# Second block: sums, norms and modulations by tile and by pieces of two feature blocks

### Which function is being tuned?

```python
def rmsnorm_2(x, g, eps=NORM_EPS):
    xf = x.astype(jnp.float32)
    y = xf * lax.rsqrt(jnp.mean(xf * xf, axis=-1, keepdims=True) + eps)
    return (y * g.astype(jnp.float32)).astype(x.dtype)
def sq_relu_mlp(h, w1, w2):
    return jnp.square(jax.nn.relu(h @ w1)) @ w2
...
    for li in range(DEPTH):
        ...
        hl = rmsnorm_2(xl, norm1_g[li]) * (1.0 + mod_l[1]) + mod_l[0]
        hc = rmsnorm_2(xc, norm1_g[li]) * (1.0 + mod_c[1]) + mod_c[0]
        ...
        xl = xl + mod_l[2] * ol
        hl = rmsnorm_2(xl, norm2_g[li]) * (1.0 + mod_l[4]) + mod_l[3]
        xl = xl + mod_l[5] * sq_relu_mlp(hl, mlp_w1[li], mlp_w2[li])
        if not last:
            xc = xc + mod_c[2] * oc
            hc = rmsnorm_2(xc, norm2_g[li]) * (1.0 + mod_c[4]) + mod_c[3]
            xc = xc + mod_c[5] * sq_relu_mlp(hc, mlp_w1[li], mlp_w2[li])
    return rmsnorm_2(xl, norm_f_g)
```

### What does the change do?

The gating and adding of a tile becomes a function (arrive) that modulated_input calls tile by tile, in turn with that tile's squares. The output product of the hybrid mixer tells its last unit by tile, and its second half is gated and added by tile. In the last chunk of layer 0's second MLP product the last tile's last two units are multiplied together at the end. One tile in gap A and two in gap B are normed on ScalarE. Modulation and splitting go by pieces of two feature blocks (four pieces a pair: ScalarE modulates pieces 0 and 1, VectorE 2 and 3), and the first products wait piece by piece. In gap C the gate is multiplied ahead of the passage, into banks 6 and 7. Left out below are the new semaphores, the lines of the old modulation and splitting, and the returns of the renamed gated_rows (add_gated_rows with its loop body as arrive).

```diff
@@ -502,13 +504,15 @@
             g.wait_ge(self.taken_by_vector, n)
     def gemm_token_major(self, tiles, count, source, width, take_scalar, take_vector, after_scalar=False,
-                         more=False, hold=None, tiles_made=None):
+                         more=False, hold=None, tiles_made=None, by_rows=False):
         per_unit = KD // UNITS
         waits = list(tiles_made or ())
+        units_left = itertools.count(count * UNITS - 1, -1)
         def product(banks, u, hi, lo, pe):
+            last_unit = next(units_left) == 0
             for n, t in enumerate(tiles):
                 if waits:
                     pe.wait_ge(*waits.pop(0))
@@ -517,38 +521,48 @@
                     last = self.three_products(pe, self.ps[:, banks + n, 0:width], self.x_hi[:, k, tokens],
                                                self.x_lo[:, k, tokens], hi[:, j, :], lo[:, j, :],
                                                k == 0, k == KD - 1)
+                if by_rows and last_unit and n < len(tiles) - 1:
+                    last.then_inc(self.rows_multiplied, 1)
             return last
         self.gemm(count, lambda i, u: source(i)[:, u * per_unit:(u + 1) * per_unit, :], (per_unit, width), product,
                   take_scalar, take_vector, after_scalar, more=more, hold=hold, tiles_made=tiles_made)
+        if by_rows:
+            self.rows_counted += len(tiles) - 1
+            ready = [(self.rows_multiplied, self.rows_counted - len(tiles) + 2 + n) for n in range(len(tiles) - 1)]
+            return ready + [(self.multiplied, self.chunks * UNITS + 2)]
     def gemm_feature_major(self, tokens, count, source, take_scalar, take_vector, after_scalar=False,
-                           finish=None, more=False, hold=None):
+                           finish=None, more=False, hold=None, parts_made=None):
+        waits = list(parts_made or ())
         def product(banks, u, hi, lo, pe):
             at = u * tokens
             first = SEQ if self.pair_ahead and u < 2 else 0
             out = self.ps[:, banks + at // BANK, at % BANK + first:at % BANK + tokens]
             for k in range(KD):
+                if waits and k % 2 == 0:
+                    pe.wait_ge(*waits.pop(0))
                 last = self.three_products(pe, out, hi[:, k, :], lo[:, k, :], self.x_hi[:, k, first:tokens],
                                            self.x_lo[:, k, first:tokens], k == 0, k == KD - 1)
             return last
-        self.gemm(count, source, (KD, P), product, take_scalar, take_vector, after_scalar, finish, more, hold)
+        self.gemm(count, source, (KD, P), product, take_scalar, take_vector, after_scalar, finish, more, hold,
+                  parts_made)
     def first_pair_times(self, made):
...
-        m0, g0 = self.chunks * UNITS, self.taken
+        m0, g0, waits = self.chunks * UNITS, self.taken, list(made)
         @self.block.tensor
         def _(pe):
-            for semaphore, value in made:
-                pe.wait_ge(semaphore, value)
             pe.wait_ge(self.taken_by_scalar, g0)
             pe.wait_ge(self.taken_by_vector, g0)
             for u in range(2):
                 pe.wait_ge(self.lo_made, m0 + u + 1 + UNITS)
                 hi, lo = self.unit(self.w_hi[:, u, :], (KD, P)), self.unit(self.w_lo[:, u, :], (KD, P))
                 for k in range(KD):
+                    if waits and k % 2 == 0:
+                        pe.wait_ge(*waits.pop(0))
                     self.three_products(self.nc.tensor, self.ps[:, u, 0:SEQ], hi[:, k, :], lo[:, k, :],
                                         self.x_hi[:, k, 0:SEQ], self.x_lo[:, k, 0:SEQ], k == 0, k == KD - 1)
         self.pair_ahead = True
@@ -590,25 +604,31 @@
             def multiply(chunk, first, last_chunk, halves):
                 for u in range(UNITS):
                     pe.wait_ge(self.lo_made, chunk * UNITS + (m0 + u + 1 + UNITS))
-                    order = list(enumerate(tiles))
+                    order = [(n, t, u) for n, t in enumerate(tiles)]
+                    if last_chunk and halves and len(tiles) == ROWS and u >= 2:
+                        order = order[0:3] if u == 2 else [(n, t, u) for n, t in enumerate(tiles[0:3])] + [
+                            (3, tiles[3], 2), (3, tiles[3], 3)]
                     if left and first and u == 0:
                         pe.wait_ge(self.taken_by_scalar, done - 1)
                         if flipped:
                             order = order[len(order) // 2:] + order[:len(order) // 2]
-                    for n, t in order:
+                    for n, t, part in order:
                         if left and first and u == 0 and n == (0 if flipped else len(order) // 2):
                             pe.wait_ge(self.taken_by_scalar, done)
                         tokens = slice(t * P, (t + 1) * P)
                         for half in (range(2) if halves else (u % 2,)):
                             columns = slice(half * BANK, (half + 1) * BANK) if halves else slice(0, BANK)
                             last = self.three_products(
-                                nc.tensor, self.ps[:, 2 * n + half, :], self.staged[:, u % 2, 0, tokens],
-                                self.staged[:, u % 2, 1, tokens], self.w_hi[:, u % 2, columns],
-                                self.w_lo[:, u % 2, columns], first and u == 0,
-                                last_chunk and (u == UNITS - 1 or (not halves and u >= 2)))
-                        if last_chunk and u == UNITS - 1 and n < len(tiles) - 1:
+                                nc.tensor, self.ps[:, 2 * n + half, :], self.staged[:, part % 2, 0, tokens],
+                                self.staged[:, part % 2, 1, tokens], self.w_hi[:, part % 2, columns],
+                                self.w_lo[:, part % 2, columns], first and u == 0,
+                                last_chunk and (part == UNITS - 1 or (not halves and u >= 2)))
+                        if last_chunk and part == UNITS - 1 and n < len(tiles) - 1:
                             last.then_inc(self.rows_multiplied, 1)
-                    last.then_inc(self.multiplied, 1)
+                        if part < u:
+                            last.then_inc(self.multiplied, 1)
+                    if order[-1][2] == u and (len(order) != 3):
+                        last.then_inc(self.multiplied, 1)
             multiply(0, True, False, True)
             with pe.Fori(0, middle) as i:
                 multiply(i + 1, False, False, True)
@@ -2629,7 +2649,7 @@
         pe.wait_ge(c.steps_done, n)
-def modulated_input(c, layer, which, tiles, y, hi, lo, stream=None):
+def modulated_input(c, layer, which, tiles, y, hi, lo, arrive=None, by_scalar=0, stream=None):
     chains, ps = c.rows_chains[:tiles], c.ps
     ss = cols(c.small, 0, ROWS)
@@ -2639,7 +2659,8 @@
     def pair_bank(p, k):
         return ps[:, 4 * p + k // 2, k % 2 * SEQ:(k % 2 + 1) * SEQ]
-    def squared(t, ch):
+    def squared(t):
+        ch = chains[t]
         @ch.block.scalar
         def _(s):
@@ -2649,13 +2670,19 @@
         ch.steps += 1
         root_of_mean(c, ch, ss[:, t:t + 1])
-    def normed(t, ch):
+    def normed(t, on_scalar):
+        ch = chains[t]
         reciprocal_of(c, ch, ss[:, t:t + 1])
-        @ch.block.vector
-        def _(v):
-            v.wait_ge(ch.steps_done, ch.steps)
-            v.tensor_scalar(y[:, t, :], xs[t], ss[:, t:t + 1], None, ALU.mult).then_inc(ch.steps_done, 1)
+        if on_scalar:
+            @ch.block.scalar
+            def _(s):
+                s.wait_ge(ch.steps_done, ch.steps)
+                s.activation(y[:, t, :], xs[t], ACT.Copy, scale=ss[:, t:t + 1]).then_inc(ch.steps_done, 1)
+        else:
+            @ch.block.vector
+            def _(v):
+                v.wait_ge(ch.steps_done, ch.steps)
+                v.tensor_scalar(y[:, t, :], xs[t], ss[:, t:t + 1], None, ALU.mult).then_inc(ch.steps_done, 1)
         ch.steps += 1
         @ch.block.tensor
@@ -2673,68 +2700,89 @@
     def column(x, p, k):
         return x[:, k, p:p + 1]
...
+    def modulated(p, j, turned):
+        piece, y_p = c.pieces[p][j], features(p)
+        if j < 2:
+            @c.block.scalar
+            def _(s):
+                for semaphore, value in turned:
+                    s.wait_ge(semaphore, value)
+                for k in (2 * j, 2 * j + 1):
+                    last = s.activation(y_p[:, k, :], pair_bank(p, k), ACT.Identity, bias=column(shift, p, k),
+                                        scale=column(scale, p, k))
+                last.then_inc(piece.steps_done, 1)
+        else:
+            @c.block.vector
+            def _(v):
+                for semaphore, value in turned:
+                    v.wait_ge(semaphore, value)
+                for k in (2 * j, 2 * j + 1):
+                    last = v.tensor_scalar(y_p[:, k, :], pair_bank(p, k), column(scale, p, k), column(shift, p, k),
+                                           ALU.mult, ALU.add)
```

(142 more changed lines are left out.)

### What did one profiled run look like?

The page is one execution under the profiler, slowest core; times in us unless marked ns, Lnnn a source line. Parts: engine busy times, 40 slices in busy tenths (PEclk is TensorE's granted clock), DMA queues, the critical chain, the costliest instruction groups (busy, mean ns, idle before and its releaser), DMA issues.

```text
span 3368.2 us, 53752 instructions
## 1 busy us (share of the span) xinstructions
PE 3128.6 (93%) x22240; PEld 2703.7 (80%) x22240; DVE 2073.4 (62%) x2928; ACT 1428.0 (42%) x2018; POOL 265.9 (8%) x327
## 2 busy tenths in 40 slices
PE   8999999898999999989998898978999989898898
PEld 8987887897987788789776788867888768787796
DVE  6876645687876564567655676754333367577555
ACT  5455454545545444454544332323222244413444
POOL 2000000000000000000100122211000001033000
PEclk9999999999999999999999899968999989988999
DMA  9965545786975564578742000012333233501454
GB/s 266 284 190 163 166 149 176 216 272 208 274 243 162 148 182 150 181 233 270 219 140 75 2 9 3 3 45 67 98 94 98 66 88 88 150 1 32 144 179 139
DMA packets 457725, 477.58 MB, mean 142 GB/s; under 512 B 18592, under 2 KB 348512, under 8 KB 457504
## 3 DMA queue, kind: packets, MB, share of 16 engines
q1 hardware_dynamic: 435968, 398.71, 39.9%
q0 software_dynamic: 21536, 75.72, 6.7%
HBM read 473.32 MB, written 1.05 MB: 141 GB/s over the span
## 4 chain that ended last, share of the span: by engine, by line
PE 74%; DVE 15%; ACT 5%; issue 4%; DMA 1%; POOL 0%; DVEq 0%; SPq 0%; ACTq 0%
PE banks L360 20%; PE banks L362 20%; PE banks L361 20%; DVE weights_lo L346 2%; ACT weights_hi L338 1%; PE banks L4872 1%; PE banks L1396 1%; PE banks L4106 1%; DVE arena L4518 1%; PE banks L4130 1%; DVE third_weights_split L346 1%; PE banks L4246 1%; DVE arena L1542 1%; PE banks L4200 1%; DVE first_input_split L1407 1%
## 5 line engine op out<-in xcount | busy, mean ns | idle before, releaser
L346 DVE TENSOR_TENSOR weights_lo<-raw_weights,weights_hi 128x1024 fp32r<-128x1024 f32 (+3 forms) x436 | 513.7, 1180 | 381.9 <-ACT weights_hi L338 348.6
L338 ACT ACTIVATE weights_hi<-raw_weights 128x1024 fp32r<-128x1024 f32 (+3 forms) x436 | 445.0, 1023 | 582.5 <-PE banks L362 556.2
L311 DVE TENSOR_TENSOR weights_lo<-raw_weights,weights_hi 128x1024 fp32r<-128x1024 f32 x152 | 186.6, 1229 | 367.0 <-ACT weights_hi L304 183.5
L360 PE MATMUL banks<-first_input_split,weights_hi 128*128 128x256 f32 (+1 forms) x1204 | 343.4, 285 | 11.1 <-DVE first_input_split L1407 4.8
L362 PE MATMUL banks<-first_input_split,weights_lo 128*128 128x256 f32 (+1 forms) x1204 | 341.1, 283 | 0.0
L361 PE MATMUL banks<-first_input_split,weights_hi 128*128 128x256 f32 (+1 forms) x1204 | 339.0, 282 | 0.0
L304 ACT ACTIVATE weights_hi<-raw_weights 128x1024 fp32r<-128x1024 f32 x152 | 160.8, 1059 | 405.7 <-PE banks L362 391.3
L346 DVE TENSOR_TENSOR third_weights_split<-raw_weights,third_weights_split 128x1024 fp32r<-128x1024 f32 (+1 forms) x192 | 229.6, 1196 | 149.6 <-ACT third_weights_split L338 127.6
L338 ACT ACTIVATE third_weights_split<-raw_weights 128x1024 fp32r<-128x1024 f32 (+1 forms) x192 | 198.6, 1034 | 235.3 <-PE banks L362 227.0
L360 PE MATMUL banks<-work_split,weights_hi 128*128 128x512 f32 (+2 forms) x792 | 275.4, 348 | 11.1 <-DVEq L2611 6.9
L362 PE MATMUL banks<-work_split,weights_lo 128*128 128x512 f32 (+2 forms) x792 | 273.2, 345 | 0.0
(11 more groups left out here) (662 smaller groups left out, 7186.5 us busy)
## 6 DMA issues: line engine op xcount, KB each, us to landing
raw_weights<-in_w_ffn_gu SPq DMA_DIRECT2D x176, 512.0 KB, 5.5
raw_weights<-in_w_in SPq DMA_DIRECT2D x144, 512.0 KB, 3.6
raw_weights<-in_mlp_w SPq DMA_DIRECT2D x128, 512.0 KB, 3.9
arena<-in_ada_w POOLq DMA_DIRECT2D x96, 512.0 KB, 5.5
raw_weights<-in_w_ffn_down SPq DMA_DIRECT2D x80, 512.0 KB, 4.3
raw_weights<-in_w_branch SPq DMA_DIRECT2D x48, 512.0 KB, 3.5
raw_weights<-in_hy_w_in SPq DMA_DIRECT2D x48, 512.0 KB, 4.3
raw_weights<-in_ssd_w_in SPq DMA_DIRECT2D x48, 512.0 KB, 3.9
```

What stands on the lines that cost most here:

```text
L311: last = v.tensor_tensor(self.w_lo[:, u % 2, :], self.raw[:, u, :], self.w_hi[:, u % 2, :].bitcast(F32), ALU.subtract)
L338: last = s.activation(hi, raw, ACT.Copy)
L346: last = v.tensor_tensor(lo, raw, hi.bitcast(F32), ALU.subtract)
L360: pe.matmul(out, left_hi, right_hi, start=start, stop=False)
```

### How fast was the old version?

| | before |
|---|---|
| median of 3 runs | 3382.29 us (3368.54 to 3384.5) |
| profiled execution: time, span | 3369.99 us, 3368.2 us |
| PE busy | 3128.6 us (93%) |
| DVE busy | 2073.4 us (62%) |
| ACT busy | 1428.0 us (42%) |
| granted TensorE clock, mean | 0.957 |
| chain of waits, by engine | PE 74%, DVE 15%, ACT 5%, issue 4%, DMA 1% |

### What was expected?

TensorE was taken to set the end, busy 93% of the span and 74% of the chain of waits. Savings of 8, 8 and 3 us sum to 19, less 2 gives 17 to 18: 3363 us, range 3347 to 3374.

### Faster or slower?

Change in run time: -0.76%.

| | before | after |
|---|---|---|
| median of 6 runs each | 3375.41 us (3364.74 to 3384.5) | 3345.20 us (3341.95 to 3355.22) |
| ratio after/before, 95% interval | | 0.9924 [0.9898, 0.9950] |
| profiled execution: time, span | 3369.99, 3368.2 us | 3345.88, 3344.2 us |
| PE, DVE, ACT busy | 3128.6, 2073.4, 1428.0 us | 3122.0, 2067.0, 1432.5 us |
| granted clock, mean | 0.957 | 0.961 |

The kernel is faster by 0.76%. Busy times move by under 7 us: most of what went is waiting. The chain of waits has the same shares by engine as before, so it can't show where; the gaps can.

The account below looks back on a forecast made before the run.

Parts of the forecast that it names:

- gap A: Hybrid mixer's last output product to first MLP product, second block: 19.2 us wait; earlier gating by tile takes 8 off.
- gap B: Before the state-space input products: 23.2 us wait; ScalarE norms and waiting by piece leave about 15, 8 off.
- gap C: Two-tile wait before the last MLP: early gate and piecewise splitting start products 2.4 us after transposes, 3 us off.
- 2 for semaphores and clock: Over the three waits: extra semaphore steps and the lower clock after each take 2 us back from the gain.
- The spread of the runs: Whole kernel: earlier runs of before spread from 3368.5 to 3384.5 us, as much as the gain.
- Strongest rival: All three waits: ScalarE's fixed order holds up tiles and weight splits, each some 5 us longer, 3397 us; chance slower 0.04.
- no stage outside the gaps changes its work: Everywhere but the second block's three TensorE waits: stages keep their work, so no gain was counted there.

Follow-up runs that it names:

- the three parts of the change undone together: Changed kernel with gating in lots, first products waiting for all pieces, and the last MLP's gate multiplied after the passage: 3360.95 us, ratio 0.9978 to the kernel before.

### Why was the prediction right?

The main cause of the measured gain is that TensorE waits less in the three gaps of the second block: 20.6 us in the two traces (10.25 in gap A before the MLP of layer 0, 6.97 in gap B before the state-space mixer, 3.42 in gap C before the last MLP), of 24.0 us between their spans and about 25.6 by the ratio 0.9924 (0.76% of 3375.4 us). With the three parts of the change undone together the gaps were only 1.9 us shorter than before, and the kernel took 0.9978 of the time before, not told from no change.

- **Sum and direction.** Forecast were 8 + 8 + 3 = 19 us in the gaps, less 2 for semaphores and clock, 17 to 18 us; measured were 20.6. That the sum is so near owes something to misses that cancel: gap A gave 2.3 us more than forecast, gap B 1.0 less. The forecast was placed on the three runs known then (median 3382.29 us); its 3363 us is 19.3 under that, so the 2 us are not in it, and a ratio of 0.994, inside the interval of 0.9898 to 0.9950. As an absolute time the median of 3345.2 us lies 2 us under the range that was given, 3347 to 3374; six runs of before have a median of 3375.4, and the measured ratio on the old median would be 3356.6 us. The spread of the runs, named as being as large as the gain, is what made the absolute number weak.
- **Gap A, forecast 8 us, measured 10.25.** The mechanism was the one named: gating starts about 4 us earlier, at 2306.65 with the products ending at 2310.69, and the first products run right behind the fourth tile's transposes. Forecast was that these end 11 us after the products; they ended 9.2 us after (2318.84 + 1.09 less 2310.69). Half of that difference is luck with the clock: the last eight transposes ran at the higher one, 1.09 us, while another execution with the same code up to there started them equally late (8.15 us after the products) and took 1.97 us for them.
- **What in gap A.** With gating started only after the last product of all tiles, gap A lost 5.2 us of its gain; with gating, sums and norms in lots altogether it lost 7.1; with the norms moved back from ScalarE to VectorE 1.1, which is inside the scatter of 1.5 us. Starting by tile is the largest part; that the norms on ScalarE give anything isn't shown. With the first products waiting for all pieces gap A lost 1.2, of which 0.9 is the clock at the last transposes, so waiting by piece gives little there.
- **Gap B, forecast 8 us and about 15 left, measured 6.97 and 15.7.** Here the two parts are worth about the same: with gating, sums and norms in lots 3.5 us were lost, with the first products waiting for all pieces 2.7. VectorE's gating and adding of four tiles does stay mostly behind the products, as was said.
- **Gap C, forecast 3 us, measured 3.4.** The first product starts 2.7 us after the transposes, 2.4 being forecast. With the gate put back behind the passage the gap lost 4.4 us, more than the 3 that its matmuls took in the kernel before: back in the middle they took 3.75, and sixteen transposes ahead of them 3.68 us instead of twice 1.09. Early, the gate's matmuls fill idle time, and in four of five traces the transposes behind them kept the higher clock. With all pieces waited for gap C lost 2.9; with all parts undone together it lost 4.4, so here the parts overlap.
- **Strongest rival, ScalarE holding up the tiles (+5 us a gap).** It didn't come: no gap came out longer. ScalarE's norms do release the first transposes in gaps A and B, but only after 1.35 and 2.08 us of idle time. What stays as the longest wait inside gap A is the fourth tile's norm on VectorE (2.41 us).
- **Gain outside the gaps.** Of the 24.0 us between the spans 6.5 are ahead of gap A. They don't belong to the change: three kernels with exactly the same code up to there took 403.0, 409.7 and 425.8 us for the hybrid mixer, in step with the granted clock (0.91, 0.89, 0.86). The forecast had that no stage outside the gaps changes its work, and none did; but one stretch of the state-space mixer took 25.1 to 26.7 us, at a clock of 0.74 to 0.80, in all four traces in which the last products ahead of gap B are multiplied in the new order of rows, and 20.2 us, at 0.92 to 1.00, in all four with the old order. That takes about 4 us back; whether the change brings it is open.
- **Left open.** Between one-by-one and joint undoing there is a difference of 3.6 us (22.3 against 18.7), and a net scatters by 1.5 us; how the last 2 us divide among what was left of the change (the finer order of modulating and splitting, the fourth tile's square, the earlier weight splits) was not tried. The part of the measured ratio beyond the gaps lies within its interval and wasn't settled.

### What carries over to other kernels?

Where a large product is followed by a chain of small steps, start the chain by tile while the last products still run: of the 10.25 us in gap A 5.2 went when only the early start, 4 us before the products' end, was undone. Waiting by piece paid where the waiting product was next in TensorE's list (2.7 us in gap B, 2.9 in gap C); where the list still held a transpose ahead of it (gap A), undoing it cost 1.2 us, most of which was the clock. To compare variants a few microseconds apart in a kernel whose runs spread by 20 or more, measure the changed stretch between two fixed instructions in each trace rather than the whole time; here such a figure still scattered by 1.5 us. Measure the unchanged stretches the same way: here one of them moved by 4 us, in step with which code the trace had.

### What did the runs show of the hardware?

Identical code in one stage, the hybrid mixer, took 403.0 us in one execution and 425.8 in another, at granted clocks of 0.91 and 0.86, with TensorE's two levels of 2.4 and 1.2 GHz; that 23 us is as much as the whole gain. The Trainium skill, "TensorE: Matmul & The Clock Gate", section "Part 1: The HAM clock gate (the "warmup" mystery)", says that the number of slow matmuls at a kernel's start varies from run to run for the same kernel, and puts the penalty of that ramp at under 1% of a typical span. No run here isolates the start; these traces show a variation of the same kind in the middle, where waits of TensorE are many, and its 23 us are 0.7% of this span.

Small work put in an idle stretch can pay beyond its own time: with the gate's four matmuls ahead of gap C's transposes, eight of these took 1.09 us behind 2.75 us of idle time; without them sixteen took 3.68 us behind 4.48 us of idle time. It isn't certain to: in one of five traces with the early gate sixteen transposes took 3.34 us behind the same 2.75 us.
